# Splitting the prompt unevenly over four cores of a hybrid Mamba and MLA step

## The chip, the cores and the metric

The kernel runs on the 8 cores of one Trainium2 chip, as one program in which each core reads its role and takes its branch. The time of an execution is that of the slowest core, in microseconds (us) on the device. The four even cores compute the prompt, the four odd ones the samples; no core waits for another.

## The reference

One inference step of a decoder trunk: a Mamba-2 (SSD) layer, then a latent attention (MLA) layer that reads one compressed K/V. The prompt is 16 meta tokens and 256 tokens, 272 positions of 2048 features; the samples are 8 sequences of 4 tokens with 1024 cached positions. In float32, cut to what matters for the prompt:

```
def mamba_layer(x, ...):
    h = rmsnorm(x, norm_g)
    proj = h @ w_in                       # 2048 -> 10304: gate z, x/B/C, dt
    xbc, conv_new = causal_conv(xbc, ...) # width 4, then silu
    dt = softplus(dt_raw + dt_bias)
    y, s = ssd_chunk_scan(xs, dt, A, Bm, Cm, s, chunk)  # 64 heads of 64, state 128, 8 groups
    y = (y + xs * D_skip) * silu(z)
    y = group_rmsnorm(y) * gate_norm
    return x + y @ w_out, conv_new, s     # 4096 -> 2048

rows = [rmsnorm(a[:512]) | rope(a[512:])]       with a = rmsnorm(x) @ w_kv_a
r    = key_inv_rms(rows, w_uk)                  # per position and head
q, gate = mla_query(x, ...)                     # x -> 512 + 2048, 512 -> 16 heads of 192
o    = softmax(mask(q_lat . rows * r)) . rows @ w_uv
y    = x + (o * silu(gate)) @ w_out
```

Both the scan and the attention are causal: position t depends on positions up to t alone. Outputs of the prompt are the layer's output y for the 256 tokens, the K/V rows of all 272 positions, and the final state and convolution rows.

## The kernel before

**Who computes what.** Each of the four prompt cores computes the whole Mamba layer, the K/V rows and the key norms for all 272 positions (the scan runs through all of them), and then the queries, the attention and the output for its own 64 tokens. So the four do the same until the queries. Sixteen heads are taken as eight sets of two, the 64 queries of one head in the lower and of the other in the upper half of a 128-wide tile.

**The Mamba stage** (`mamba_stage`) keeps features on partitions and positions along the free dimension: `x`, `h`, `y` are tiles of 128 features by 272 positions. It runs over 8 groups. Per group, 10 in-blocks (4 of the gate z, 6 of x, B and C; `in_block`) multiply 16 k-tiles of `h` with one unit of weights each, and 16 out-blocks (`out_block`) of the group before multiply its 4 k-tiles of `y`, four blocks to a unit. A unit is 1 MiB: 128 partitions by 2048 float32. That makes 14 units a group, 108 in the stage (group 0 has its z blocks where the others have out-blocks; the last group's out-blocks are in the tail).

**A product** is made of three, since float32 operands are split into a high and a low part of the type fp32r (`mm3`, lines 101 to 105):

```
nc.tensor.matmul(out, a[0], b[0], start=start, stop=False)        # L103
nc.tensor.matmul(out, a[0], b[1], start=False, stop=False)        # L104
return nc.tensor.matmul(out, a[1], b[0], start=False, stop=stop)  # L105
```

Here a is the weight pair, 128 by 128, and b the pair of 272 columns.

**How a unit arrives.** There are two raw buffers, two high and two low ones. SyncE starts the transfer of unit u when both low halves of unit u-2 are made (`unit`, L472 to L479). ScalarE copies it in two halves to the high part once it has landed and the blocks of unit u-2 are done (`split`, L687). POOL subtracts to make the low part of each half (L549, in order, from unit 2 on). TensorE waits for the low half (`low_wait`) and for its bank (`bank_free`). VectorE takes each result bank away: `evac` (L829 to L844) scales by the inverse norm, `add_out` (L846 to L849) adds to `x`. Between the blocks TensorE has the scan: `pair_y` (L631), `prompt_state` (L639), the transpositions, the norm sums (L646). Their order is written out by hand.

**The tail** (`prompt_tail`) uses another supply: 42 slabs of 1 MiB in plain float32 through a ring of seven (16 of the gate and 4 of the query input, `first_slab`, L1324 and L1329; 6 of the query weights, `queries`, L1346; 16 of the output weights, `outputs`, L1433), and 13 more split units (4 out, 5 K/V, 4 for the key norms). Slab products have 64 columns of the tile `hb` as weights and 512 as columns, two at a time in the two halves of the array. They are interleaved by hand with the out-blocks, the K/V blocks and the key norms (`k_sum`, L1294). Then come the sets: `scores` (L1369, L1371), maximum, exponential (L1638), `turn_probs` (L1380), `of_rows` (L1396, L1397), `values` (L1414), `turn_gated` (L1422), `outputs`, and the residual (L1450). Two copies and two stores (L1239) end it. Query steps beside it: squares (L1626), the scale of all queries (L1759).

`build` takes the prompt program on even cores and `sample_program` on odd ones.

## Time and profile before

| | us |
|---|---|
| median of the runs | 1022.01 (1019.19 to 1088.9, 3 runs) |
| the profiled execution, its own time | 1019.04 |
| its span on cores 0, 2, 4, 6 (prompt) | 1017.0, 1014.5, 1014.0, 1014.0 |
| its span on cores 1, 3, 5, 7 (samples) | 947.2, 965.1, 937.2, 952.4 |
| TensorE busy on core 0 | 977.4 (96%) |
| POOL, VectorE, ScalarE busy | 582.8 (57%), 561.4 (55%), 529.8 (52%) |
| DMA on core 0 | 192.52 MB, mean 189 GB/s |

The profile follows one execution; the rows are core 0's where no other is named. A matmul's recorded duration overlaps that of the next, since products are pipelined, so the time that a product takes of TensorE is read from start to start. PE is TensorE's products, PEld its weight loads, PEclk the granted share of its clock. A wait in brackets behind a row names what ended it.

### The profile page before, as it was taken

The numbers are of one execution on the slowest core, as the hardware profiler recorded it, in microseconds if no ns is written. First come the engines' busy times: TensorE is split into PE (matmuls) and PEld (weight loads), VectorE is DVE, ScalarE is ACT, GpSimd is POOL, SyncE is SP. The second block draws the span as 40 slices with busy tenths as digits, with TensorE's granted clock in tenths as the row PEclk, the third lists the DMA queues.
The fourth block names the chain that finished last, engine by engine and source line by source line (L and its number), as shares of the span: only waits on it lengthen the run. The fifth ranks groups of instructions, "written<-read, shape, count | busy, mean of one in ns | idle before, by whom it ended". The sixth has DMA issues, their size and how long they took to land. (4 is left out here: it accounts for less than half of the span.)

```text
span 1017.0 us, 17688 instructions; the slowest of 8 cores (937.2 to 1017.0 us)
## 1 busy us (share of the span) xinstructions
PE 977.4 (96%) x7238; PEld 853.7 (84%) x7238; DVE 561.4 (55%) x881; ACT 529.8 (52%) x930; POOL 582.8 (57%) x242
## 2 busy tenths in 40 slices
PE   5999999999999999999999999999988999998997
PEld 5999998998999899999999999899876567766442
DVE  6782485268517752864386348626886452545300
ACT  6555566555646554655555555655684333345310
POOL 0677775876677767766785777577654335411000
PEclk9999999999999999999999999999999999999999
DMA  8256554655365445454575456455773999546281
GB/s 288 90 191 211 185 188 136 218 177 177 129 237 175 148 147 194 164 183 130 176 184 175 143 184 185 138 173 182 171 216 109 322 362 365 217 193 200 115 326 69
DMA packets 36885, 192.52 MB, mean 189 GB/s; under 512 B 6256, under 2 KB 7472, under 8 KB 16064
## 3 DMA queue, kind: packets, MB, share of 16 engines
q1 hardware_dynamic: 36800, 191.34, 56.4%
q8 instruction: 59, 0.97, 0.4%
q14 instruction: 26, 0.21, 0.1%
HBM read 187.93 MB, written 3.39 MB: 188 GB/s over the span
## 5 line engine op out<-in xcount | busy, mean ns | idle before, releaser
L549 POOL TENSOR_TENSOR p_w_lo<-p_raw,p_w_hi 128x1024 fp32r<-128x1024 f32 x214 | 525.1, 2476 | 250.9 <-ACT p_w_hi L687 222.5
L103 PE MATMUL bank<-p_h_hi,p_w_hi 128*128 128x272 f32 x1280 | 377.3, 295 | 13.2 <-DVE p_w_lo L284 11.5
L105 PE MATMUL bank<-p_h_hi,p_w_lo 128*128 128x272 f32 x1280 | 372.3, 291 | 0.0
L104 PE MATMUL bank<-p_h_lo,p_w_hi 128*128 128x272 f32 x1280 | 370.1, 289 | 0.0
L687 ACT ACTIVATE p_w_hi<-p_raw 128x1024 fp32r<-128x1024 f32 x214 | 214.5, 1050 | 223.9 <-PE bank L105 188.6
L103 PEld LDWEIGHTS bank<-p_h_hi,p_w_hi 128*128 128x128 f32 x1280 | 242.7, 190 | 14.7 <-DVE p_w_lo L284 11.5
L104 PEld LDWEIGHTS bank<-p_h_lo,p_w_hi 128*128 128x128 f32 x1280 | 243.3, 190 | 0.3
L105 PEld LDWEIGHTS bank<-p_h_hi,p_w_lo 128*128 128x128 f32 x1280 | 242.7, 190 | 0.0
L856 DVE SCALAR_TENSOR_TENSOR p_cacc<-p_cbuf,p_conv_w,p_cacc 128x272 f32<-128x272 f32 x144 | 156.2, 1085 | 18.1 <-ACT p_cacc L696 14.7
L103 PE MATMUL bank<-p_y_hi,p_w_hi 128*128 128x272 f32 x448 | 131.7, 294 | 3.1 <-DVE p_x L849 3.1
L105 PE MATMUL bank<-p_y_hi,p_w_lo 128*128 128x272 f32 x448 | 129.1, 288 | 0.0
L104 PE MATMUL bank<-p_y_lo,p_w_hi 128*128 128x272 f32 x448 | 128.6, 287 | 0.0
L1252 POOL TENSOR_TENSOR p_w_lo<-p_raw,p_w_hi 128x1024 fp32r<-128x1024 f32 x22 | 52.8, 2421 | 81.0 <-ACT p_w_hi L1553 81.0
L837 DVE TENSOR_TENSOR p_gate<-bank,p_rs 128x272 f32<-128x272 f32 x32 | 14.1, 441 | 152.4 <-PE bank L105 152.4
L849 DVE TENSOR_TENSOR p_x<-p_x,bank 128x272 f32<-128x272 f32 x112 | 48.7, 435 | 79.3 <-PE bank L105 79.2
L103 PEld LDWEIGHTS bank<-p_y_hi,p_w_hi 128*128 128x128 f32 x448 | 84.2, 188 | 9.3 <-DVE p_cbuf L844 5.3
L104 PEld LDWEIGHTS bank<-p_y_lo,p_w_hi 128*128 128x128 f32 x448 | 84.5, 189 | 0.0
L105 PEld LDWEIGHTS bank<-p_y_hi,p_w_lo 128*128 128x128 f32 x448 | 84.2, 188 | 0.0
L909 DVE TENSOR_TENSOR p_y<-p_y,p_gate 128x272 f32<-128x272 f32 x32 | 65.2, 2054 | 0.6
L734 ACT ACTIVATE p_dec<-p_cumb,p_cum_n 128x272 f32<-128x272 f32 x174 | 58.7, 400 | 0.1
L927 DVE SCALAR_TENSOR_TENSOR p_y<-p_y,p_gate_norm,p_y_rstd 128x272 f32<-128x272 f32 x32 | 32.3, 1064 | 12.2 <-ACT p_y_rstd L751 12.2
L696 ACT ACTIVATE p_cacc<-p_cbuf,p_conv_b,p_conv_w 128x272 f32<-128x272 f32 x48 | 28.8, 600 | 10.9 <-DVE p_cbuf L844 10.9
(250 smaller groups left out, 1206.4 us busy)
## 6 DMA issues: line engine op xcount, KB each, us to landing
p_raw<-in_a_units SPq DMA_DIRECT2D x111, 1024.0 KB, 5.4
t_slab<-in_b_w_in SPq DMA_DIRECT2D x20, 1024.0 KB, 15.9
t_slab<-in_b_w_out SPq DMA_DIRECT2D x16, 1024.0 KB, 7.4
p_cumb<-cum_rows SPq DMA_DIRECT2D x30, 272.0 KB, 5.8
t_slab<-in_q_units SPq DMA_DIRECT2D x6, 1024.0 KB, 7.0
p_raw<-in_kva_units SPq DMA_DIRECT2D x5, 1024.0 KB, 13.0
p_raw<-in_uk_units SPq DMA_DIRECT2D x4, 1024.0 KB, 6.4
t_w_uv<-in_w_uv SPq DMA_DIRECT2D x4, 1024.0 KB, 8.1
```

The costliest lines, as they stand in the source:

```text
L103: nc.tensor.matmul(out, a[0], b[0], start=start, stop=False)
L104: nc.tensor.matmul(out, a[0], b[1], start=False, stop=False)
L105: return nc.tensor.matmul(out, a[1], b[0], start=False, stop=stop)
L549: nc.gpsimd.tensor_tensor(w_lo[u % 2][:, c], raw[u % 2][:, c], w_hi[u % 2][:, c].bitcast(F32), ALU.subtract).then_inc(lo_done, 1)
L687: nc.scalar.activation(w_hi[u % 2][:, c], raw[u % 2][:, c], ACT.Copy).then_inc(hi_done, 1)
L696: nc.scalar.activation(cacc[:, k, :], cbuf[k % 2][:, 0:CO], ACT.Identity, bias=m["conv_b"][:, g, k:k + 1], scale=m["conv_w"][:, g, k, 0:1] ...
L734: last = nc.scalar.activation(dc[0:n, PAIR_AT[t]:PAIR_AT[t + 1]], cum_at(g, p)[0:n, e % 2, TILE_AT[t]:TOK], ACT.Relu, bias=m["cum_n"][0:n, ...
L849: nc.vector.tensor_tensor(x[:, c, :], x[:, c, :], DENSE[at["o", g, c] % 2][:, 0:TOK], ALU.add).then_inc(out_out.sem, 1)
L856: ins = nc.vector.scalar_tensor_tensor(acc, buf[:, t:t + CO], m["conv_w"][:, g, k, t:t + 1], acc, op0=ALU.mult, op1=ALU.add)
L909: nc.vector.tensor_tensor(y[:, p, :], y[:, p, :], gate[g % 2][:, p, :], ALU.mult).then_inc(y_gated.sem, 1)
L927: last = nc.vector.scalar_tensor_tensor(y[:, p, :], y[:, p, :], m["gate_norm"][:, g, p:p + 1], m["y_rstd"][:], op0=ALU.mult, op1=ALU.mult)
L1252: nc.gpsimd.tensor_tensor(w_lo[n % 2][:, c], raw[n % 2][:, c], w_hi[n % 2][:, c].bitcast(F32), ALU.subtract).then_inc(lo_done, 1)
```

## The change

The prompt is cut into four uneven parts. Each prompt core computes Mamba, K/V rows and key norms only for the positions that its queries can see:

- core 0 (`LAST_PART`, "a"): all 272 positions, and 32 queries (the last ones) in place of 64. Four heads lie side by side (WAYS 4, SETS 4); its outputs are 512 columns wide.
- cores 4 and 6 (`MIDDLE_PART`, "b"): 240 positions, 64 queries from 176 and from 112.
- core 2 (`FIRST_PART`, "c"): 144 positions, 64 queries from 48, and then, in a block of its own behind the tail (`queries_again`), 64 more from 16, of which the first 32 are taken. This second round loads all 42 slabs again, seven of them ahead at the store of the first outputs. Its steps are those of the tail in plain order, with nothing of the kv side between.

On core 2 the split products change (`dense3`): high weights take the high and the low side of b in one product of 2 x 144 = 288 columns, and low weights the high side in one of 144. The two sides are summed afterwards by VectorE (`folded`, a copy and an addition per in-block; an addition more per out-block). For this `h`, `y`, `lat` and `kv` lie with both sides next to each other. Tiles of positions are 3 on cores 0, 4, 6 and 2 on core 2 (`NT`). The sample program is as it was. The diff, cut to its core:

```diff
-TOK = N_META + SEQ
+ALL_TOK = N_META + SEQ
+LAST_PART = Part("a", ALL_TOK, 32, ALL_TOK - 32)
+MIDDLE_PART = Part("b", ALL_TOK - 32, 64, None)
+FIRST_PART = Part("c", P + N_META, 64, 48, again=N_META, wide=True)
...
+def dense3(nc, part, bank, a, b, both, start, stop):
+    if not part.wide:
+        return mm3(nc, bank[:, 0:part.TOK], a, b, start, stop)
+    sides = bank[:, 0:2 * part.TOK].rearrange("p (s t) -> p s t", s=2)
+    if not stop:
+        nc.tensor.matmul(sides, a[0], both, start=start, stop=False)
+    last = nc.tensor.matmul(bank[:, 0:part.TOK], a[1], b[0], start=False, stop=False)
+    return nc.tensor.matmul(sides, a[0], both, start=False, stop=True) if stop else last
...
-                    last = mm3(nc, DENSE[n % 2][:, 0:TOK], (w_hi[u % 2][:, c], w_lo[u % 2][:, c]),
-                               (m["h_hi"][:, j, :], m["h_lo"][:, j, :]), j == 0, j == KT - 1)
+                    both = m["h_both"][:, :, j, :] if part.wide else None
+                    last = dense3(nc, part, DENSE[n % 2], (w_hi[u % 2][:, c], w_lo[u % 2][:, c]),
+                                  (m["h_hi"][:, j, :], m["h_lo"][:, j, :]), both, j == 0, j == KT - 1)
...
+            def folded(bank, kind, g, k):
+                if not part.wide:
+                    return bank
+                if in_at[kind, g, k]:
+                    dve.wait_ge(in_out, in_at[kind, g, k])
+                v(nc.vector.tensor_copy(m["fold"][:], bank[:, TOK:2 * TOK]))
+                v(nc.vector.tensor_tensor(m["fold"][:], m["fold"][:], bank[:, 0:TOK], ALU.add))
+                return m["fold"]
...
-                nc.vector.tensor_tensor(x[:, c, :], x[:, c, :], DENSE[at["o", g, c] % 2][:, 0:TOK], ALU.add).then_inc(out_out.sem, 1)
+                bank = DENSE[at["o", g, c] % 2]
+                if part.wide:
+                    v(nc.vector.tensor_tensor(x[:, c, :], x[:, c, :], bank[:, TOK:2 * TOK], ALU.add))
+                nc.vector.tensor_tensor(x[:, c, :], x[:, c, :], bank[:, 0:TOK], ALU.add).then_inc(out_out.sem, 1)
...
+def queries_again(nc, m, psum, d, slab_in, part):
...
+            for i in range(RING_N, SLABS):
+                sp.wait_ge(slab_used, i - RING_N + 1)
+                sp.dma_start(slab_view(slab[place(i)], d, i, part), slab_of(d, i, part)).then_inc(slab_in[place(i)], 16)
+            sp.wait_ge(y_out, 2)
+            sp.dma_start(d["y_out_again"], m["y_rows"][:]).then_inc(y_stored, 16)
...
+            for i in range(FREE_AT, Q0):
+                first_slab(i)
...
+            for n in range(Q_SLABS):
+                queries(n)
+            pe.wait_ge(q_rows, 1)
+            for n in range(4):
+                turn_queries(n)
+            pe.wait_ge(q_out, 4)
+            scores(0)
+            scores(1)
+            for j in range(SETS):
+                turn_probs(j)
+                if j + 2 < SETS:
+                    scores(j + 2)
...
-        with nc.If(role < SAMPLE_CORE):
-            prompt_program(nc, psum, d, ctx, first)
+        with nc.If(role < 1):
+            prompt_program(nc, psum, d, slab_in, first, PARTS[0])
         with nc.Else():
-            sample_program(nc, sample_memory(nc), psum, d, ctx)
+            with nc.If(role < 2):
+                prompt_program(nc, psum, d, slab_in, first, PARTS[1])
+            with nc.Else():
+                with nc.If(role < SAMPLE_ROLE):
+                    prompt_program(nc, psum, d, slab_in, first, PARTS[2])
+                with nc.Else():
+                    sample_program(nc, sample_memory(nc), psum, d, ctx)
...
+QUERIES = ((240, 32), (48, 64), (176, 64), (112, 64))
+PART_OF = (LAST_PART, FIRST_PART, MIDDLE_PART, MIDDLE_PART)
```

## Rows read from the trace of the kernel before

**Rows 1.** The cores: span, and mean granted TensorE clock.

```profile
core 0: 1017.0 us, clock 0.994
...
core 3: 965.1 us, clock 0.822
```

**Rows 2.** Windows of core 0: length, busy of PE, PEld, DVE, ACT, POOL (instructions), PEclk, DMA share, GB/s.

```profile
600.00:697.00 97.00, 96.64 (x755) 91.65 (x754) 57.74 (x87) 54.61 (x93) 68.99 (x30) 1.00 0.55 168
811.00:836.00 25.00, 25.00 (x158) 15.44 (x158) 12.12 (x25) 8.02 (x12) 5.92 (x4) 1.00 1.01 344
836.00:884.00 48.00, 45.60 (x314) 36.35 (x313) 20.02 (x29) 16.38 (x26) 26.64 (x12) 1.00 0.75 286
884.00:937.00 53.00, 48.91 (x319) 34.86 (x317) 26.50 (x47) 24.49 (x56) 11.11 (x5) 0.97 0.57 210
937.00:1010.00 73.00, 70.44 (x422) 30.61 (x420) 13.06 (x33) 17.23 (x53) 0.00 (x0) 1.00 0.51 190
```

**Rows 3.** Line L615, two products a group: durations, first and last start.

```profile
L615 PE MATMUL bank<-p_xc x16: 176/182/190, 81.7 to 750.3; 128*16 128x16 f32 x16
```

**Rows 4.** Timeline of PE at the end of the Mamba stage: start, us, instruction.

```profile
786.11 0.29 PE L103 MATMUL bank<-p_y_hi_last,p_w_hi 128*128 128x272 f32 x1
...
787.11 0.28 PE L105 MATMUL bank<-p_y_hi_last,p_w_lo 128*128 128x272 f32 x1
787.48 1.94 PE L1329 MATMUL bank<-t_slab,t_hb 128*64 128x512 f32 x8
```

**Rows 5.** Timeline at the end of the kernel.

```profile
1002.37 7.09 PE L1433 MATMUL bank<-t_slab,t_ogT 128*64 128x512 f32 x32
```

**Rows 6.** Timeline of ACT, 474 to 488: three successive units' splits.

```profile
475.25 2.01 ACT L687 ACTIVATE p_w_hi<-p_raw 128x1024 fp32r<-128x1024 f32 x2 [2.95 <-DMA p_raw<-in_a_units]
...
487.05 1.06 ACT L687 ACTIVATE p_w_hi<-p_raw 128x1024 fp32r<-128x1024 f32 x1 [3.47 <-DMA p_raw<-in_a_units]
```

**Rows 7.** Timeline of POOL in the same stretch.

```profile
476.39 4.74 POOL L549 TENSOR_TENSOR p_w_lo<-p_raw,p_w_hi 128x1024 fp32r<-128x1024 f32 x2 [1.80 <-ACT p_w_hi L687]
```

**Rows 8.** Line L479, the transfers of the units: issues, and time to landing.

```profile
L479 SPq DMA_DIRECT2D p_raw<-in_a_units x108: 327/328/584, 16.8 to 763.5; - x108
...
DMA to landing us min/median/max: 4.7/5.4/7.6
```

**Rows 9.** The tile p_raw from 563 to 589: landing of its four transfers.

```profile
DMA to landing us min/median/max: 4.9/5.0/5.1
```

**Rows 10.** Timeline of PE on core 1: products of 512 columns, two consecutive L104.

```profile
401.68 0.40 PE L104 MATMUL bank<-s_uk_lo,s_a_hi 128*128 128x512 f32 x1
...
402.39 0.40 PE L104 MATMUL bank<-s_uk_lo,s_a_hi 128*128 128x512 f32 x1
```

**Rows 11.** Timeline of PE, 960 to 993: values, rows and outputs of a set.

```profile
959.90 1.09 PE L1414 MATMUL bank<-t_w_uv,t_olT 128*64 128x128 f32 x16 [0.21 <-ACT t_olT L1653]
...
968.59 1.88 PE L1396 MATMUL bank<-t_pT,t_rows_n 128*128 128x512 f32 x4
...
970.82 3.65 PE L1433 MATMUL bank<-t_slab,t_ogT 128*64 128x512 f32 x16
```

**Rows 12.** Groups by line and form, 895 to 966: busy us, mean ns | idle before.

```profile
L1759 DVE TENSOR_TENSOR t_q<-t_q,t_qss 128x1536 f32<-128x1536 f32 x1 | 2.7, 2747 | 1.1 <-ACT t_qss L1563 1.1
...
L1414 PEld LDWEIGHTS bank<-t_w_uv,t_olT 128*64 128x64 f32 x64 | 3.4, 136 | 1.0 <-ACT t_olT L1653 0.5 <-issue 0.2
...
L1626 ACT ACTIVATE t_q<-t_q 128x192 f32<-128x192 f32 x8 | 2.8, 356 | 0.1
...
L1396 PEld LDWEIGHTS bank<-t_pT,t_rows_n 128*128 128x128 f32 x16 | 2.7, 189 | 3.3 <-issue 3.1
```

**Rows 13.** Timeline of ACT, 68 to 72: the split of unit 8.

```profile
69.39 2.01 ACT L687 ACTIVATE p_w_hi<-p_raw 128x1024 fp32r<-128x1024 f32 x2 [2.71 <-DMA p_raw<-in_a_units]
```

**Rows 14.** A window of core 1, columns as in rows 2.

```profile
620.00:640.00 20.00, 12.84 (x60) 1.57 (x64) 0.00 (x0) 0.00 (x0) 0.00 (x0) 0.59 1.01 398
```

**Rows 15.** Timeline of PE at 759: the state product of a group.

```profile
759.50 2.93 PE L639 MATMUL bank<-p_xwp,p_b_n 128*128 128x512 f32 x6
```

More of the change, by code:

```diff
@@ L626, in pair_y @@
                 mix_done.wait(pe, g, 2 * p + 1)
-                for t in range(3):
+                for t in range(NT):
                     k = TILE_N[t]
@@ L636, in prompt_state @@
                 bn_out.wait(pe, g, 1)
-                xn_out.wait(pe, g, 2)
-                for t in range(3):
-                    last = nc.tensor.matmul(BN[:, :], m["b_n"][0:TILE_N[t], t, :], m["xwp"][0:TILE_N[t], t, :], start=t == 0, stop=t == 2)
+                xn_out.wait(pe, g, NT - 1)
+                for t in range(NT):
+                    last = nc.tensor.matmul(BN[:, :], m["b_n"][0:TILE_N[t], t, :], m["xwp"][0:TILE_N[t], t, :], start=t == 0, stop=t == WHOLE)
                 last.then_inc(sp_done.sem, 1)
@@ L731, in decay @@
                 dc = dec_at(g, e)
-                for t in range(3):
+                for t in range(NT):
                     n = TILE_N[t]
@@ L1101, in tail_memory, with slab_of @@
+    assert max(ends) <= m["layer_end"]
+    places = [m["h_at"], max(ends) if max(ends) + SLAB * 4 <= m["layer_end"] else free]
+    assert places[1] == max(ends) or free + SLAB * 4 <= SBUF_END, part.name
+    t["slab"] = m["slab"] + [nc.alloc_sbuf_tensor_at(f"t_{part.name}_slab{k}", [P, SLAB], F32, offset=at) for k, at in enumerate(places)]
     assert len(t["slab"]) == RING_N
     return t
-def slab_of(d, i):
+def slab_of(d, i, part):
     kind, k = FIRST_SLABS[i] if i < Q0 else (None, None)
@@ L1338, in queries @@
             def queries(n):
-                c, i = n // 2, Q0 + n
+                i = Q0 + n
                 slab_wait(pe, i)
-                for a in range(2):
-                    l = 2 * (n % 2) + a
-                    for g in range(2):
-                        at = (2 * a + g) * 512
-                        last = nc.tensor.matmul(QB[c][group(g), :], m["qaT"][:, l, :], slab[i % RING_N][:, at:at + 512], start=l == 0, stop=l == LT - 1)
+                if WAYS == 2:
+                    c, parts, wide = n // 2, (2 * (n % 2), 2 * (n % 2) + 1), 512
+                else:
+                    c, parts, wide = (0, (n,), 512) if n < LT else (1, (2 * (n - LT), 2 * (n - LT) + 1), 256)
+                for a, l in enumerate(parts):
+                    for g in range(WAYS):
+                        at = (WAYS * a + g) * wide
+                        last = nc.tensor.matmul(QB[c][group(g), 0:wide], m["qaT"][:, l, :], slab[i % RING_N][:, at:at + wide], start=l == 0, stop=l == LT - 1)
                 last.then_inc(slab_used, 1)
@@ L1819, in _ @@
             out(KV0)
-            for g in range(2):
-                last = nc.vector.tensor_copy(m["rs_two"][:, g, :], rs[:, bass.ds(first_query, Q)])
+            for g in range(WAYS if part.again is not None else 0):
+                nc.vector.tensor_copy(m["rs_again"][:, g, :], rs[:, part.again:part.again + Q])
+            for g in range(WAYS):
+                last = nc.vector.tensor_copy(m["rs_two"][:, g, :], rs[:, mine])
             last.then_inc(rs_two, 1)
```

850 lines of the change are left out of this document (606 added, 244 removed).

## The prediction

> **What bounds the kernel now.** The view of the cores comes first: the even cores, which run the prompt program, set the end (1017.0 us on core 0), while the sample cores end by 965.1 [rows 1]. The profiled run's own time is 1019.0, so 2 us lie around the span; that time is 0.3% under the median of 1022.01, and I make my sums against it. The split does not touch the sample cores, so there are 54 us to win before they become the bound.
>
> The windows by stage show a prompt core [rows 2]. In a Mamba stretch TensorE is busy 96.64 of 97 us and POOL 69, at 0.55 of the DMA engines. In the slab stretch the DMA engines are full (344 GB/s) and TensorE is full too; after that TensorE is busy again and the DMA half idle. The start of the same block in the first and last group lies 668.6 us apart, 95.5 us for each of seven periods [rows 3]. What fills them is product after product: from 786.11 to 787.11 lie eight of 272 columns, so one every 125 to 126 ns [rows 4]. The first slab product starts at 787.48 [rows 4]. From there: slabs and out units to about 836, kv to 884, heads to 937, attention to 1009.5 where the last product ends, and 7.5 us of copy, store and end [rows 2, 5].
>
> Under TensorE lies the next bound. A unit's raw buffer is free only when POOL has ended its two low halves; one unit takes ACT 2.01 us, and POOL 4.74 from 1.14 us after ACT began, so 5.9 us from start of split to a free buffer [rows 6, 7]. Then its transfer lands in 4.7 to 7.6 us, median 5.4 [rows 8]. With two buffers a unit can come every (landing + 5.9)/2. Where ACT waits for the transfer, its splits indeed start at 475.25 and, two units on, at 487.05, 5.90 each [rows 6]; in another stretch the landing is 5.0 [rows 9], which gives 5.45. Fourteen units per group are 83 or 76 us, hidden today under 95.5 of products.
>
> **Core of 240 positions (two cores).** Every split unit is 16 k-steps of three products; 108 units in the Mamba stage and 13 in the tail make 5808 products. The slope per column comes from 512 columns, 237 ns per product (three in 0.71 us) [rows 10] against 125.7 for 272: 0.46 ns a column. So 240 columns cost 111, 14 to 15 less, and 5808 x 14 = 81 us: this core ends near 936 in its span, and its supply bound of 83 us a group, just under the 86 that its products then take, doesn't hold it much. Bounds: nothing gained (1017) if a product is held by something else, such as its weights; 86 if it falls in proportion (5808 x 125.7 x 32/272).
>
> **Core of 272 positions, 32 queries.** Its Mamba stage is untouched, so its first slab stays at 787. Four ways of 32 queries halve the slab products; then the transfers bind. Stage of slabs and out units: 14.4 MB at 344 GB/s [rows 2] = 42 instead of 49 us. Heads: 53 becomes 42, since the split products (4 units, 3 x 64 x 0.126 = 24 us) and key sums stay, while query products, turns and sets halve. Attention to end: the stage of 73 us halves in scores, values and outputs (16 slabs x 1.83 = 29 us [rows 11], of which 15 go), but nine of its 16 out slabs come after buffers free, each 1.05 MB / 344 = 3.05 us, so 52. Sum 787 + 42 + 42.5 + 42 + 52 + 7.5 = 973, time 975.
>
> **Core of 144 positions, two rounds.** Its k-step is one product of 288 columns, 125.7 + 16 x 0.46 = 133 ns, and one of 144. By the slope the latter is 67, but each brings 128 columns of weights, whose load shows 189 ns against 136 for 64 columns [rows 12]: 54 per 64, so 107 for 128 when loads stream. Between 67 and 189 I take 107: 0.24 us a step, 3.9 a unit. That is below the 5.45 to 5.9 of the supply; even at 189 it is 5.2. So TensorE stops being the bound and transfer, ACT and POOL become it: they work on whole weight units, which no position makes smaller. The DVE's extra folds (10 pairs and 16 adds of some 0.25 us, 9 us a group) lie under DVE idle time: it is busy 58 of 97 us today [rows 2], and its other work shrinks with the columns; without that cover they would cost 9 us a group.
> I take 5.85 us a unit, near the tight stretch, since supply bound is what the whole stage now is. Unit 8's split starts at 69.39 in the trace after a wait for its transfer [rows 13]; in front of it some waits for TensorE and the dt chain fall away, so I put its first low half at 67. Then 99 units x 5.85 = 579 to 646, and 16 for the last blocks, the norm chain and the first out blocks (27 today, half of it small operations that shorten): first slab at 662. Slabs and out units 42 (704), kv 43 (747), heads 45 (792), attention with 64 queries 65 instead of 72.5, as 144 keys shorten scores and turns (857).
> The second round then stands alone at the end. Its first seven slabs are fetched at the store of the first outputs (1.5), begin 3.5 later, and 26 more of the 33 others must pass before the query side: 26 x 3.05 = 79, plus 2: 943. Then a chain with nothing beside it. Queries: three copies (2.1), rope (about 3.3), eight squares of 0.36 and their read of 0.19 as an estimate, a scale of 2.75, roots and four turns of about 1.9 = 19 [rows 12]; scores and exponentials of eight sets 15.5; 8 products with rows at 2.0 = 16; values 8 x 1.05 = 8.4; outputs 8 x 3.65 = 29 [rows 11]; the waits of the turns between values and outputs 6; residual and copies 4: 98, to 1041. Plus 7.5 = 1048, so a time of 1050. Slabs of the outputs are in long before. Bounds of the parts: supply 5.33 (landing 4.7) to 6.6 (7.6) a unit, of which 5.4 to 6.05 is likely as a mean (-45 to +20); chain 98 less 15 or plus 20; round's slabs 26 x 2.85 to 3.4 us.
> The Trainium skill (DMA: Bandwidth & Descriptors, Anatomy of one DMA) puts a transfer at about 2.0 us plus its bytes over 436 GB/s, for transfers issued by GpSimd; an estimate from that page is 4.4 us for 1 MiB, and the sum would then be 5.15 a unit and about 980. The trace's shortest landing is 4.7, its median 5.4 [rows 8].
>
> **Rivals.** (A) The transfers land in 5 us or less once TensorE's stage is less dense; they do so in one stretch [rows 9], and no more than one load is on its way at a time. At 4.9 a unit is 5.4, 99 x 0.45 = 45 us less: 1005; with a chain 10 shorter 995, faster by over 2%. It decides at a mean landing of 4.9. Against it: stretches with tighter spacing landed later [rows 6]. Chance 0.16.
> (B) TensorE's clock in the second round. A slab's eight products take 1.94 us [rows 4] of a 3.05 us slab period, and the query chain leaves TensorE idle for most of 19 us. On the sample core 12.84 busy of 20 us went with a granted clock of 0.59 [rows 14]. At half clock the 98 us chain, some 55 of it products, grows by up to 45, I take 25: 1075. Chance 0.08. The Trainium skill (TensorE: Matmul & The Clock Gate, What's actually happening) says the gated level is 1.2 of 2.4 GHz; here the prompt cores show 0.99 over a busy span [rows 1], so the question is whether the last 100 us stay busy.
> (C) The fast form of these products does not hold at 240 and 144 columns; no row shows one below 272. The nearest row in plain float32 is three products of 512 columns (six records) in 2.93 us [rows 15], 977 ns each, so 458 for 240 columns. Then the middle cores take 5808 x 0.33 = 1.93 ms more, about 2950 us. The 144-column product would cost 275 ns on the first core, 0.41 a step, 6.5 a unit. It decides from 145 ns a product on. Chance 0.12.
> (D) The change does not do what it says for the 240 cores: a product of 240 columns takes as long as one of 272, because its 128 columns of weights, 189 ns a load [rows 12], set its pace. These cores then end where they do now, 1014 to 1017, about 1016 us, if the 144 core is not later. Today's pace is 125.7 at 272 columns, not far over the 107 that I take for a load, which leaves that open; the slope up to 512 columns speaks against it. Chance 0.06.
>
> **How the numbers follow.** The forecast case, the 144 core bound by supply and a second round in line, has 0.58: **1050 us**, with an own range of 1018 to 1075. A measurement of this kernel tells about 2% from no change, so the bounds are 1002 and 1042. Faster: 0.14 of A and 0.04 of the forecast case = 0.18. Same: 0.02 of A, 0.17 of the forecast case and D = 0.25. Slower: 0.37 of the forecast case, B and C = 0.57. The range is 988 (A with a short chain) to 1090 (B with a landing of 6.1); C lies beyond it.
>
> **What would show it.** On the 144 core: ACT waiting for the transfer before nearly every split, split starts 5.85 apart, TensorE busy 70 to 75% of Mamba, first slab near 662, second round from 859 to 1041. On the 240 cores: three products per 333 ns, end near 936. On the 272 core: first slab at 787, end near 973. Wrong if TensorE is at 95% in the 144 core's Mamba stage (its steps cost more than 0.36), if the 240-column product takes over 126 ns, or if landings average under 5.0 us.

## The result, and the profile after

The changed kernel takes 1173.49 us in the median (1160.07 to 1195.59) against 1021.08 before; the ratio is 1.1425, with a 95% interval of 1.1276 to 1.1574. It is slower by 14%: the direction of the forecast, and the core that it named, but 123 us above its 1050 and outside its range. The chip has a faster and a slower state, and the ratio compares runs in the faster one alone, so it is not the quotient of the two medians.

The cores of the profiled execution (1160.07 us, span 1158.4), to be read against [rows 1]:

```profile
core 0: 986.4 us, clock 0.980
...
core 2: 1158.4 us, clock 0.874
core 3: 962.0 us, clock 0.805
core 4: 980.5 us, clock 0.962
...
core 6: 975.5 us, clock 0.967
```

Core 2, with 144 positions and two rounds, is alone at the end. Core 0 gained 31 us and cores 4 and 6 gained 34 and 38; none of it counts. The stages of core 2, as windows (columns as in [rows 2]): two of the Mamba stage, the slab stage, the first round's attention, the second round's score-to-output stretch.

```profile
250.00:340.00 90.00, 70.16 (x486) 63.79 (x485) 68.37 (x116) 45.70 (x83) 69.17 (x30) 0.91 0.54 193
600.00:697.00 97.00, 82.14 (x527) 74.73 (x526) 69.86 (x132) 53.95 (x100) 71.86 (x31) 0.86 0.58 172
737.00:790.00 53.00, 51.58 (x312) 30.35 (x312) 27.69 (x65) 16.84 (x28) 19.21 (x10) 1.00 0.99 346
880.00:958.00 78.00, 76.91 (x382) 30.25 (x382) 8.71 (x29) 13.80 (x46) 0.00 (x0) 0.80 0.47 168
1060.00:1151.00 91.00, 82.83 (x406) 32.67 (x404) 11.17 (x35) 14.86 (x49) 0.00 (x0) 0.79 0.30 106
```

Where [rows 2] had TensorE at 96.64 of 97 us, it is now at 70 of 90 and 82 of 97. VectorE, which was to have less to do with half the columns, is busier: 68 of 90 us against 58 of 97. The first slab product, line L1422 now, and the second round's, L2090, date the stages (durations min/median/max, first and last start):

```profile
L1422 PE MATMUL bank<-p_c_slab,t_c_hb x104: 592/592/1117, 737.7 to 826.7; 128*64 128x512 f32 x104
...
L2090 PE MATMUL bank<-p_c_slab,t_c_hb x104: 592/592/1112, 964.9 to 1013.2; 128*64 128x512 f32 x104
```

So the Mamba stage ends 76 us later than the forecast's 662. The first tail takes 220 us, to its last product at 957.7, in place of 195; from there to the end of the second round's query products it is 84 us in place of 86, and the chain behind them takes 109 in place of 98. Of the 110 us that the span is longer than forecast, 76 lie in the Mamba stage, 25 in the first tail and 11 in the last chain, less 2 in the second round's slabs.

What holds the Mamba stage shows in the timeline of core 2 at 329 to 341, in a group's out-blocks. VectorE, POOL, TensorE:

```profile
332.82 6.65 DVE L911 SCALAR_TENSOR_TENSOR p_c_cacc<-p_c_cbuf,p_c_conv_w,p_c_cacc 128x144 f32<-128x144 f32 x3
339.39 0.29 DVE L903 TENSOR_TENSOR p_c_x<-p_c_x,bank 128x144 f32<-128x144 f32 x1
```

```profile
329.74 9.56 POOL L590 TENSOR_TENSOR p_c_w_lo<-p_c_raw,p_c_w_hi 128x1024 fp32r<-128x1024 f32 x4 [4.15 <-ACT p_c_w_hi L730]
```

```profile
340.08 0.61 PE L120 MATMUL bank<-p_c_y_both,p_c_w_hi 128*128 128x288 f32 x1 [5.87 <-DVE p_c_x L904]
```

Three operations of the convolution, 0.37 us each when nothing disturbs them, take 6.65 us. They end at 334.64, 337.11 and 339.47, each 0.16 to 0.17 us behind one of POOL's subtractions (334.48, 336.94, 339.31). TensorE waits 5.87 us for the sums of its out-blocks, which stand behind them in VectorE's queue. ScalarE, whose work is also in order, stands still for the convolution:

```profile
345.87 0.45 ACT L761 ACTIVATE p_c_xc<-p_c_cacc 128x288 f32<-128x288 f32 x1 [10.39 <-DVE p_c_cacc L911]
```

The next unit had landed at 339.86; it is split only behind that operation, at 347.44, and so the transfer two units on waits too. The convolution, the three columns kept for the next step and the gate's scaling, each min/median/max over the span:

```profile
L911 DVE SCALAR_TENSOR_TENSOR p_c_cacc<-p_c_cbuf,p_c_conv_w,p_c_cacc x144: 354/369/2545, 37.1 to 699.5; 128x144 f32<-128x144 f32 x144
...
L895 DVE TENSOR_TENSOR p_c_conv_new<-p_c_fold,p_c_rs x48: 160/260/2395, 36.0 to 692.6; 128x3 f32<-128x3 f32 x48
...
L889 DVE TENSOR_TENSOR p_c_gate<-p_c_fold,p_c_rs x32: 307/1001/2468, 74.8 to 650.9; 128x144 f32<-128x144 f32 x32
```

An operation on three columns takes up to 2.4 us, as long as one of POOL's. It is so throughout: ahead of the first slab, 153 operations of VectorE on core 2 took over 0.3 us more than the least of their line and shape, and every one of them ended within 0.19 us behind the end of a subtraction on POOL. VectorE stands still until POOL's operation is over (the lock, below).

Summed over the operations of VectorE ahead of the first slab, the time above each line's own minimum is 255 us on core 2 and 199 on core 4 (called the excess below). The kernel before had it too, 174 us on core 0 ahead of its first slab, 85 of it in its convolution line:

```profile
L856 DVE SCALAR_TENSOR_TENSOR p_cacc<-p_cbuf,p_conv_w,p_cacc x144: 491/502/2647, 32.4 to 744.0; 128x272 f32<-128x272 f32 x144
```

There TensorE was the bound and did not wait for it. The change made it worse as well as visible. The gate's and the convolution's scalings read a PSUM bank before, and read the folded sum in SBUF now, so that both their sources lie in SBUF; that is 72 of the 255 us. Another 41 come from the product of `p_c_dec` with `p_c_cb` (L955), which had two sources in SBUF before as well, and 0.7 us of excess: there it did not fall under POOL's operations.

### The profile page after: what moved, and what is told of

Its sections match the earlier page's. It is cut to its first block and busy times, and to the rows that moved or that the text cites. A ratio compares the mean times of both kernels' runs of the same rounds, so it can differ in the third digit from the quotient of the medians.

```text
span 1158.4 us, 15281 instructions; the slowest of 8 cores (932.3 to 1158.4 us)
## 1 busy us (share of the span) xinstructions
PE 927.4 (80%) x5740; PEld 698.5 (60%) x5740; DVE 642.8 (55%) x1240; ACT 476.1 (41%) x943; POOL 567.3 (49%) x242
## 5 line engine op out<-in xcount | busy, mean ns | idle before, releaser
L590 POOL TENSOR_TENSOR p_c_w_lo<-p_c_raw,p_c_w_hi 128x1024 fp32r<-128x1024 f32 x214 | 510.1, 2407 | 216.1 <-ACT p_c_w_hi L730 182.2
L120 PE MATMUL bank<-p_c_h_both,p_c_w_hi 128*128 128x288 f32 x1200 | 351.2, 376 | 84.0 <-POOL p_c_w_lo L590 43.3
L120 PEld LDWEIGHTS bank<-p_c_h_both,p_c_w_hi 128*128 128x128 f32 x1200 | 252.8, 211 | 99.2 <-issue 45.0
L121 PE MATMUL bank<-p_c_h_both,p_c_w_lo 128*128 128x144 f32 x1280 | 301.8, 246 | 0.0
L730 ACT ACTIVATE p_c_w_hi<-p_c_raw 128x1024 fp32r<-128x1024 f32 x214 | 214.1, 1048 | 166.5 <-DMA p_c_raw<-in_a_units 148.5
L121 PEld LDWEIGHTS bank<-p_c_h_both,p_c_w_lo 128*128 128x128 f32 x1280 | 267.2, 212 | 0.0
L911 DVE SCALAR_TENSOR_TENSOR p_c_cacc<-p_c_cbuf,p_c_conv_w,p_c_cacc 128x144 f32<-128x144 f32 x144 | 150.2, 1043 | 19.2 <-ACT p_c_cacc L739 15.7
L120 PE MATMUL bank<-p_c_y_both,p_c_w_hi 128*128 128x288 f32 x336 | 105.9, 377 | 25.0 <-DVE p_c_x L904 19.0
L121 PE MATMUL bank<-p_c_y_both,p_c_w_lo 128*128 128x144 f32 x448 | 98.1, 262 | 0.0
L121 PEld LDWEIGHTS bank<-p_c_y_both,p_c_w_lo 128*128 128x128 f32 x448 | 90.6, 218 | 0.0
L1344 POOL TENSOR_TENSOR p_c_w_lo<-p_c_raw,p_c_w_hi 128x1024 fp32r<-128x1024 f32 x22 | 52.3, 2397 | 74.6 <-ACT p_c_w_hi L1678 74.6
L955 DVE TENSOR_TENSOR p_c_dec<-p_c_dec,p_c_cb 128x160 f32<-128x160 f32 x58 | 56.6, 1015 | 0.6 <-ACT p_c_dec L782 0.6
L122 PE MATMUL bank<-p_c_y_both,p_c_w_hi 128*128 128x288 f32 x112 | 42.1, 376 | 0.0
```

The lines of the kernel that those rows point to most:

```text
L120: nc.tensor.matmul(sides, a[0], both, start=start, stop=False)
L121: last = nc.tensor.matmul(bank[:, 0:part.TOK], a[1], b[0], start=False, stop=False)
L122: return nc.tensor.matmul(sides, a[0], both, start=False, stop=True) if stop else last
L590: nc.gpsimd.tensor_tensor(w_lo[u % 2][:, c], raw[u % 2][:, c], w_hi[u % 2][:, c].bitcast(F32), ALU.subtract).then_inc(lo_done, 1)
L730: nc.scalar.activation(w_hi[u % 2][:, c], raw[u % 2][:, c], ACT.Copy).then_inc(hi_done, 1)
L911: ins = nc.vector.scalar_tensor_tensor(acc, buf[:, t:t + CO], m["conv_w"][:, g, k, t:t + 1], acc, op0=ALU.mult, op1=ALU.add)
```

## Experiments

First slab (of core 2 unless said), unit spacing (start of a split to the next, mean of units 20 to 104) and landing (mean of the units' transfers issued from 100 to 640 us) are read the same way in all traces. All but the time comes from one profile a run; half_transfer and warm_filler were timed once:

| run | time, us | first slab | us a unit | mean landing | excess |
|---|---|---|---|---|---|
| changed kernel | 1173.5 | 737.7 | 6.41 | 5.30 | 255 |
| fold_in_psum | 1157.5 | 732.0 | 6.35 | 5.39 | 211 |
| narrow | 1402.6 | 957.3 | 8.23 | 5.27 | 170 |
| low_in_quarters | 1137.9 | 723.7 | 6.28 | 5.41 | 218 |
| both_wide | 1185.6 | 746.4 | 6.50 | 5.41 | 268 |
| half_transfer | 1133.2 | 725.9 | 6.27 | 4.23 | 271 |
| low_sliver | 989.2 | 556.1 | 4.65 | 5.76 | 9 |
| lock_kept | 1075.8 | 648.8 | 5.49 | 5.41 | 203 |
| supply_kept | 1183.6 | 762.5 | 6.57 | 8.89 | 8 |
| supply_kept_half | 1146.5 | 722.2 | 6.19 | 8.40 | 8 |
| low_on_vector | 1114.7 | 690.5 | 5.99 | 5.48 | 36 |

Single runs of the changed kernel spread by 3%, with core 2's own half-clock stretches, so a difference of 15 us in the time alone says little; the first slab moves by 3 us between like traces (737.7, 740.3 and 738.7).

The spacing can be taken apart. With two buffers, two spacings are the time from a unit's issue to the issue two units on. Means of units 20 to 104, in us:

| run, core | issue to landing | landing to split | split to low part | to next issue | half the sum |
|---|---|---|---|---|---|
| changed kernel, 2 | 5.32 | 1.50 | 5.97 | 0.03 | 6.41 |
| half_transfer, 2 | 4.28 | 2.09 | 6.07 | 0.03 | 6.24 |
| low_sliver, 2 | 5.58 | 1.30 | 2.40 | 0.03 | 4.65 |
| supply_kept_half, 2 | 8.46 | 0.07 | 2.41 | 1.46 | 6.20 |
| low_on_vector, 2 | 5.47 | 2.75 | 3.67 | 0.03 | 5.96 |
| changed kernel, 4 | 5.52 | 1.64 | 6.03 | 0.03 | 6.61 |
| low_sliver_240, 4 | 5.38 | 4.15 | 2.41 | 0.03 | 5.98 |

The prediction's sum holds all of it but the step from landing to split, the time in which a unit lies in its buffer and ScalarE does not split it: 1.50 us in the changed kernel, 127 us over these 85 units. For 43 of them ScalarE stood for a result of VectorE and for 17 for TensorE's blocks; for the rest it was at other work of its queue.

**The second round's price.** In `Part`:

```diff
-FIRST_PART = Part("c", P + N_META, 64, 48, again=N_META, wide=True)
+FIRST_PART = Part("c", P + N_META, 64, 48, wide=True)
```

> The 144-position core leaves out its second round of 64 queries (the output of the prompt's first 32 tokens is left out). If the second round is a pure addition at the end, that core's last product of the first round stays at 957.6 and it ends near 967, 191 us earlier, and the time is that of the 272-position core, about 988. If the second round's code or memory also slows what lies before it, the first slab product moves from 737.7 as well.

991.09 us, a ratio of 0.9707 (0.9679 to 0.9735); core 2 ends at 968.3 with its first slab at 740.3. The round is a pure addition of 190 us. Without it, which leaves out 32 tokens, core 0 with 987.4 is the bound.

**Where the folded sum lies.**

```diff
-                v(nc.vector.tensor_tensor(m["fold"][:], m["fold"][:], bank[:, 0:TOK], ALU.add))
-                return m["fold"]
+                v(nc.vector.tensor_tensor(bank[:, 2 * TOK:3 * TOK], m["fold"][:], bank[:, 0:TOK], ALU.add))
+                return bank[:, 2 * TOK:3 * TOK]
```

> Only the place of the folded sum changes: VectorE writes it into the unused 144 columns of the same PSUM bank, so the scaling that follows reads PSUM and SBUF in place of two SBUF tiles. Theory 1 (a VectorE operation with two SBUF sources stands still while POOL subtracts): the scaling and the three-column operation, 1267 and 981 ns in the mean, fall to about 300 and 160, 70 us of waiting in the queue of VectorE go, and the core's first slab product moves from 737.7 to 700 to 715. Theory 2 (the supply of units alone sets the Mamba stage): no change, 737. Theory 3 (TensorE's half clock sets it): no change.

The two scalings left the list of stretched operations, as theory 1 said, but the first slab moved only from 737.7 to 732.0, not to 700 to 715. The excess fell by 44 us, not 70: the operations behind them in the queue now meet POOL. The time's change is not clear of the spread.

**Three short products.** `wide=False` for core 2 (and two decisions on memory that hung on the same flag):

```diff
-FIRST_PART = Part("c", P + N_META, 64, 48, again=N_META, wide=True)
+FIRST_PART = Part("c", P + N_META, 64, 48, again=N_META, wide=False)
```

> The 144-position core takes three products of 144 columns per step, as the other cores do, without the 288-column product and without the folds. Theory 1: the two-source scalings are gone, 70 us of waits and 24 us of copies and additions less on VectorE. A step is three weight loads, 107 ns each, 0.32 us, 5.1 us a unit, still under the supply of 5.7: first slab product 695 to 715. If the 288-column product is what keeps this core fast, a unit costs 1.3 us more and the first slab comes after 800. If the short products lose the fast rate (more than 240 ns each), the stage grows by hundreds of us.

1402.6 us, a ratio of 1.3675 (1.36 to 1.3751), first slab at 957.3. The 695 to 715 of theory 1 missed; the slab came after 800, as the second case says, but not by its 1.3 us a unit. At full clock a 144-column product follows the last by 112 ns, near the 107 that was taken for its weight load, and as long as one of 240 columns takes on core 4. But the clock does not stay:

```profile
120.00:220.00 100.00, 100.00 (x465) 94.79 (x465) 32.46 (x50) 34.96 (x62) 43.34 (x19) 0.50 0.31 102
```

TensorE is busy 100 of 100 us and its granted clock is 0.50, the lower level, 1.2 GHz; 468 of the first 700 us go that way, against 144 with the 288-column product (the expectations' 147 counts a stretch past 700). Being busy with short products is not enough for the clock. That is what the 288-column form is worth here.

**Smaller operations on POOL**, all prompt cores:

```diff
-                    nc.gpsimd.tensor_tensor(w_lo[u % 2][:, c], raw[u % 2][:, c], w_hi[u % 2][:, c].bitcast(F32), ALU.subtract).then_inc(lo_done, 1)
+                    for at in (c.start, c.start + 512):
+                        s = slice(at, at + 512)
+                        last = nc.gpsimd.tensor_tensor(w_lo[u % 2][:, s], raw[u % 2][:, s], w_hi[u % 2][:, s].bitcast(F32), ALU.subtract)
+                    last.then_inc(lo_done, 1)
```

> POOL makes the low parts of the Mamba stage in operations of 512 columns in place of 1024, twice as many, on all prompt cores. Theory 1: a two-source operation of VectorE waits for the end of one POOL operation, so its waits halve (272 us over the minimum on the 144-position core to about 140, 211 to 110 on the 240-position cores); the first slab product comes 20 to 40 us earlier on the 144-position core (700 to 718) and 10 to 25 us on the 240-position cores (733 to 748 from 758). Theory 2: POOL's fixed cost is paid twice, 0.1 us or so a unit, nothing earlier, up to 10 us later. The 272-position core, whose TensorE is busy throughout, does not change by over 3 us in either.

First slab 14 us earlier on core 2 (723.7) and 13 on core 4 (745.1 from 758.4), the time's ratio to before 1.1152 (1.1122 to 1.1181) in place of 1.1425. The direction is theory 1's, the size under it: the longest wait did halve (convolution line, maximum 1476 ns from 2545), but more operations met one (the convolution line's median is 1266 ns, against 369 in the changed kernel), so that the excess fell only to 218. The gain is there on the 240-position cores as well; on core 4 the half clock before 700 us fell from 38 to 10.

**More columns for the clock.**

```diff
-    last = nc.tensor.matmul(bank[:, 0:part.TOK], a[1], b[0], start=False, stop=False)
+    last = nc.tensor.matmul(sides, a[1], both, start=False, stop=False)
```

> On the 144-position core the low weights take both sides too (288 columns in place of 144; the product of the two low parts comes in, which is right but not needed). TensorE has more to do: 0.266 in place of 0.245 us a step at full clock. Clock theory (TensorE's low use of its columns drops the granted clock to half for 147 us before 700, and the half-clock stretches set the pace where they fall): half clock before 700 falls under 60 us, and the first slab comes earlier than 737.7, by 20 us or so. Lock and supply theories: the clock has no part in it, so nothing earlier; 0 to 10 us later.

Half clock before 700 fell from 144 to 92 us and the first slab came 9 us later. More columns do raise the clock. What the clock costs this run doesn't say: the wider product also gives TensorE some 36 us more of work over 108 units (16 x 0.021 us each), against 51 us less at half clock ahead of the first slab, worth 26 at most. Another run bears on it more: supply_kept_half, below, has nearly the changed kernel's half clock ahead of the first slab (150 us against 160) and none of the lock, and there a unit is split 0.07 us after it lands. So the half clock without the lock does not hold up the units, at a spacing of 6.2.

**POOL's subtraction nearly taken away**, on core 2:

```diff
+                    s = slice(c.start, c.start + 64) if part.again is not None else c
-                    nc.gpsimd.tensor_tensor(w_lo[u % 2][:, c], raw[u % 2][:, c], w_hi[u % 2][:, c].bitcast(F32), ALU.subtract).then_inc(lo_done, 1)
+                    nc.gpsimd.tensor_tensor(w_lo[u % 2][:, s], raw[u % 2][:, s], w_hi[u % 2][:, s].bitcast(F32), ALU.subtract).then_inc(lo_done, 1)
```

> On the 144-position core POOL makes only 64 of each 1024 columns of the low parts (the rest of the low weights is left out, so that core's results are not right). POOL's subtraction falls from 2.4 to about 0.2 us, its lock of VectorE and its 4.7 us in the supply with it; a unit's supply is (5.4 + 2.3)/2 = 3.9 us, TensorE's own 3.9 becomes the bound, about 62 us a group. If POOL (lock and supply together) is what makes the stage long: first slab at 560 to 600. If the clock alone does: it stays above 700. The part of half clock shows which way round the two are coupled.

The first slab came at 556.1, 182 us earlier, under the lower end of what was expected, and core 2 ended at 972.0. The same three lines of VectorE:

```profile
L912 DVE SCALAR_TENSOR_TENSOR p_c_cacc<-p_c_cbuf,p_c_conv_w,p_c_cacc x144: 355/369/372, 39.2 to 520.6; 128x144 f32<-128x144 f32 x144
...
L896 DVE TENSOR_TENSOR p_c_conv_new<-p_c_fold,p_c_rs x48: 161/161/250, 38.3 to 516.7; 128x3 f32<-128x3 f32 x48
...
L890 DVE TENSOR_TENSOR p_c_gate<-p_c_fold,p_c_rs x32: 307/308/310, 60.0 to 488.4; 128x144 f32<-128x144 f32 x32
```

Every maximum has come down to the minimum; the excess is 9 us in place of 255. TensorE is the bound of that stage, 87 of 90 us:

```profile
250.00:340.00 90.00, 87.26 (x683) 81.19 (x682) 54.00 (x176) 64.17 (x115) 12.52 (x38) 1.00 0.69 237
```

**Half of each transfer**, on core 2:

```diff
-                sp.dma_start(raw[u % 2][:], d["a_units"][u]).then_inc(raw_in[u % 2], 16)
+                some = slice(0, UNIT // 2 if part.again is not None and u > 2 else UNIT)
+                sp.dma_start(raw[u % 2][:, some], d["a_units"][u][:, some]).then_inc(raw_in[u % 2], 16)
```

> On the 144-position core each unit's transfer brings only its first half (the second half of each unit's weights is left out). Landing falls from 5.4 to about 3.5 us, so the supply of a unit from 5.7 to 4.7. If the supply chain sets the stage: 108 x 1.0 us earlier, first slab near 640. If the lock of VectorE or the clock set it, since units come late mostly where ACT, in order, is held by VectorE's late results: 0 to 30 us earlier.

The landing fell by 1.07 us, and the supply's (landing + 5.9)/2 from 5.6 to 5.1 us a unit; the spacing went from 6.41 to 6.27 and the first slab 12 us earlier. Most of what the transfer gave was lost again behind it, where a unit now lay 2.09 us in place of 1.50 before its split. The transfer alone, which rival A turned on, is not what holds the stage.

**The lock without the supply, and the supply without the lock.** lock_kept has low_sliver's edit, and behind each sliver

```diff
+                        pool.wait_ge(zeroed, 2 * (u - 2) + n + 1)
+                        nc.gpsimd.tensor_tensor(dummy[1][:], dummy[0][:], dummy[0][:], ALU.subtract).then_inc(zeroed, 1)
```

> On the 144-position core POOL makes only 64 of each 1024 columns of the low parts (the rest is left out) and behind each does a full subtraction of 1024 columns on tiles that nobody needs. The low part is ready as early as in low_sliver, so the raw buffer is free 2.4 us earlier than in the changed kernel, but POOL is busy as long as there. If POOL's busy time counts through VectorE (operations with two SBUF sources stand still under it): VectorE's excess over its minimum returns from 9 to 200 us or more and the first slab, 556 without the extra subtractions, is back at 690 to 730. If it counts through the supply of units: POOL can serve a unit every 5.2 us, 73 us a group, first slab at 640 to 660 with the excess of no account.

Subtractions of tiles that nobody needs bring VectorE's excess from 9 back to 203 us and the first slab from 556 to 648.8. But POOL's own throughput alone would have allowed no better than 640 to 660, so that the 93 us are not told apart. supply_kept and supply_kept_half have low_sliver's edit and, in front of each transfer, another of 1 MiB or 512 KB:

```diff
+                if part.again is not None and u > 2:
+                    if u > 3:
+                        sp.wait_ge(spare_in, 16 * (u - 3))
+                    sp.dma_start(spare[:], d["a_units"][u]).then_inc(spare_in, 16)
```

> The other way round, on the 144-position core: POOL makes only 64 of 1024 columns (the rest of the low parts is left out), no extra subtraction, but in front of each unit's transfer stands another of 1 MiB to an unused tile, so that a unit lands about 8 to 9 us after its issue and units come every 5.2 to 5.7 us, as slowly as in the changed kernel. Supply theory: first slab back near 640 to 660. What is then missing to 737.7 is VectorE's standing still. If units come every 5.5 us and the stage is still 640, the supply alone is worth 85 us of the 182 and the lock the rest.

> As supply_kept, with 512 KB in front of each unit's transfer in place of 1 MiB, since there units came every 6.9 us, slower than in the changed kernel: POOL makes 64 of 1024 columns (the rest of the low parts is left out) on the 144-position core and VectorE is free. Units should come every 5.4 to 5.8 us. If the supply as such makes the stage: first slab at 650 to 675, near the 662 of the prediction's sum, and the rest to 737.7 is VectorE's standing still under POOL. If it comes at 720 or later with units at 5.6 us, the lock counts for nothing.

Both overshot. Their spacings of 6.57 and 6.19 us are longer than the changed kernel's supply of 5.6, as SyncE issued later too, so the first slabs at 762.5 and 722.2 don't say how much the lock is worth. They say something else. Without the lock the spacing is the supply's own sum: (8.46 + 2.41 from split to low part + 1.46 from there to the next issue)/2 = 6.17 against 6.19 measured. With the lock, in the changed kernel, the same sum, (5.32 + 5.97 + 0.03)/2, gives 5.66, and 6.41 is measured. Those 0.75 us a unit, some 80 us over the stage, are the part that the sum did not hold.

**The 240-position cores.** low_sliver's edit there too (`part.TOK < ALL_TOK`):

> As low_sliver, and on the two 240-position cores too (low parts mostly left out there as well). Their product of 240 columns takes 112 ns, which alone would have brought the first slab from 787 to about 715, but it came at 758.4, with 199 us of VectorE's excess. If POOL is what held these cores as well: first slab at 710 to 722 and the core's end at 925 to 945. If not: 750 to 760.

Their first slab came at 683.4, better than expected, with an excess of 7 in place of 199, and they ended at 905.1 and 902.5 in place of 980.5 and 975.5. So POOL, through the lock and the supply together, cost those cores 75 us as well. The supply alone would not have held them: transfer and low part come to (5.52 + 6.03 + 0.03)/2 = 5.79 us a unit in the changed kernel, less than the 5.98 at which units follow in this run, where TensorE is busy 89.61 of 90 us.

**Keeping TensorE busy in the second round's query chain.**

```diff
+            for _n in range(14):
+                nc.tensor.matmul(psum[2][:, 0:3 * TOK], ident[:], m["k_t"][:, 0:3, :].rearrange("p h t -> p (h t)"), start=True, stop=True)
             pe.wait_ge(q_rows, 1)
```

> In the second round of the 144-position core, 14 products of 432 columns are put behind the last query slab, where TensorE otherwise waits 10.6 us for the scaled queries; they write a bank that is written anew before it is used. Clock theory: the granted clock, 0.60 from 1036 to 1060 and 0.79 after, stays near 1, and the stretch from the first score to the last output product falls from 90.2 to about 80 us. Without an effect of the idle time before: 90 stays. The wait for the scaled queries may end up to 2 us later if the filler is too long.

Core 2's windows of the filled wait's end and of the stretch behind it:

```profile
1070.00:1080.00 10.00, 7.47 (x30) 3.96 (x28) 4.00 (x4) 1.89 (x9) 0.00 (x0) 0.95 0.06 13
1081.00:1175.00 94.00, 88.40 (x408) 35.14 (x408) 10.52 (x34) 14.28 (x48) 0.00 (x0) 0.72 0.28 103
```

The filler ran from 1063.3 to 1074.7 and brought the clock to full from 1065 to 1079. Then it fell to half for 41 us all the same, 1.9 us ahead of the first score; the stretch took 93.8 us in place of 90.2, with 53 us at half clock against 39.5 in the changed kernel. So filling the long wait is not enough. What lowers the clock there stays open: between the filler and the first score TensorE turns the queries, with 0.84 us of idle time between its steps. It is one run.

**The low part on VectorE.** From group 1 on, in the two smaller parts, POOL has nothing to do in the Mamba stage:

```diff
+            def low(u):
...
+                for n, c in enumerate(HALVES):
+                    dve.wait_ge(hi_done, 2 * (u - 2) + n + 1)
+                    nc.vector.tensor_tensor(w_lo[u % 2][:, c], raw[u % 2][:, c], w_hi[u % 2][:, c].bitcast(F32), ALU.subtract).then_inc(lo_done, 1)
...
+                    low(unit_at(g) + k + 1)
                     heads(g - 1, k)
```

> From group 1 of the Mamba stage on, VectorE makes the low parts on the 144- and the 240-position cores, in its own queue right behind the scaling of the block before; POOL is idle there. The arithmetic is the same. Two SBUF sources of 1024 columns should take VectorE some 1.1 us, 2.3 us a unit, 32 us a group. Theory (POOL's running holds VectorE, and POOL's 4.7 us a unit lengthen the supply): VectorE, 37 us a group on the 144-position core without the lock, comes to 69 of TensorE's 64 there and to 65 of 84 on the 240-position cores; first slab at 580 to 630 (737.7 in the changed kernel) and at 680 to 700 (758.4); ends at 1000 to 1050 and 900 to 925, time 1000 to 1050. Rival (VectorE simply has too much work, and POOL's help was right): first slab of the 144-position core at 730 or later.

Its line on core 2 (min/median/max):

```profile
L1062 DVE TENSOR_TENSOR p_c_w_lo<-p_c_raw,p_c_w_hi x196: 1205/1219/1227, 91.3 to 676.6; 128x1024 fp32r<-128x1024 f32 x196
```

1114.66 us, a ratio to before of 1.0941 (1.0897 to 1.0984) in place of 1.1425. All of the work is done, with POOL idle, and core 2's first slab is 47 us earlier, at 690.5. That is short of the 580 to 630 expected, and the 240-position cores gained 4 us, not 60. In its queue VectorE now stands in wait for ScalarE's high part, and TensorE for VectorE's sums behind it: on core 2 TensorE's idle time before the out-blocks, ended by `p_c_x`, is 35.7 us, where it was 19.0, and a landed unit lies 2.75 us before its split, where it lay 1.50.

**The same on all prompt cores:**

> As low_on_vector, on the 272-position core too. TensorE is busy throughout its Mamba stage, so its end stays at 982 to 992 in either theory; VectorE there has about 35 + 32 us of work in 95. If VectorE becomes late on this core, its first slab moves from 788.9 by more than 5 us. The time stays that of the 144-position core.

Core 0 went from 985.6 to 1035.1 us, with its clock from 0.984 to 0.959: a miss. Moving the subtraction costs the TensorE-bound core 50 us, 47 of them ahead of its first slab, although VectorE's excess falls there from 174 to 28. VectorE waits 70 us in its queue for ScalarE's high parts; that this is the reason is argued and not shown. The time, 1113.16, is core 2's.

**Together**: quarters, fold in PSUM and both_wide:

> The three together: low parts in quarters, the folded sum in PSUM, low weights by both sides. Clock theory and lock theory, adding up: first slab of the 144-position core at 690 to 705 in place of 737.7, that core's end 1100 to 1115, the time about 1110 to 1125. If the gains overlap, the first slab stays near the 723.7 of quarters alone.

1135.31 us in the median, the first slab at 717.3: the gains overlap, and nothing here comes near the kernel before. With low_sliver, where core 2's low parts are left out, 989.21 us shows what the split would give if that core's Mamba stage were bound by TensorE.

## Why the prediction was wrong

The step that failed is the one on the core of 144 positions: that transfer, ACT and POOL "become" the bound at 5.85 us a unit, and that VectorE's extra folds "lie under DVE idle time". The supply itself was sized well: the changed kernel's transfers and low parts come to 5.66 a unit, and without the lock the same kind of sum agrees with the spacing (6.17 and 6.19). But a unit took 6.41, because VectorE, with its results in TensorE's and ScalarE's way, stands still while POOL subtracts, and landed units wait for it. Of the 76 us by which the Mamba stage is longer than forecast, 57 are this spacing over 99 units (6.42 against 5.85), 11 a later start (the first low half of unit 8 at 78 in place of 67) and 8 the last blocks.

The rows for it were there before the result: the convolution line's mean of 1085 ns for 272 columns (the page's 156.2 us for 144 operations), when its own minimum is 491, and TensorE did not wait for it. I read VectorE's 58 busy of 97 us as work. Some 22 us a group of it were waits (174 over eight groups), and the prediction took POOL's 69 of 97 as a cost of the supply alone.

The Trainium skill (SBUF — State Buffer, SBUF: two separate sides) says that VectorE and GpSimd share a pair of ports, held by one instruction at a time, and that an operation of VectorE with two SBUF inputs contends with one of GpSimd that reads SBUF. By that rule the folds, which turn PSUM sources into SBUF ones, were a loss to be counted ahead. The trace agrees: 2.4 us for three columns, and 161 ns once POOL was short. But the folds are the smaller part: fold_in_psum took 44 us of excess away and moved the first slab by 6; the convolution met the lock before the change too.

How the 182 us that low_sliver gave back divide between the lock and POOL's time in the supply is settled only within bounds. The lock can be worth at most the wait between landing and split, 0.75 us a unit or some 80 us. The shorter low part takes 3.57 us off two spacings, and TensorE then becomes the bound. What is shown: the transfer is worth little (half_transfer, 12 us), the excess goes and comes with POOL's subtractions, and taking them off POOL with all work done gives 47 us.

Point by point:
- Core 0 kept its Mamba stage (first slab at 788.9 for 787) and ended at 986.4 for 973. The 13 us lie in the tail; I made no run on them.
- The 240-column product follows the last by 112 ns, for 111 forecast. That is luck in part: the 144-column product takes 112 as well, so the slope from 512 to 272 columns, which gave the 111, does not go on below 240. The core ended near 978 for 936, because its waits on VectorE were put at nothing. With most of the low parts left out it ended near 904, 32 under the forecast; where these 32 come from is open.
- The 288- and the 144-column product take 246 ns together at full clock, for 240 forecast. What the forecast left out of the Mamba stage is that the clock falls there: 144 of the first 700 us at half. narrow and both_wide show that it rises with the columns of a product, low_sliver that it rises when the waits go (24 us at half in 556). What it costs beside the lock is not measured.
- The second round: slabs 84 us for 86, the query chain 18 for 19. Its terms as written add up to over 20, and the bounds of the supply should be 5.3 and 6.75 in place of 5.33 and 6.6; neither changes the account. Scores to last output took 90 for 79, at a granted clock of 0.79. Rival B had that as its place and cause, TensorE's clock in the second round, with 25 us; it took 11. warm_filler shows that filling the idle query chain does not bring the clock back. The first tail's 25 us lie beside the same sign, 0.80 with TensorE busy 77 of 78 us; no run separates them from the rest.
- Rival A (landings of 5 us or less) could not have decided: at 4.23 us only 12 us came. Rival C (the fast form of the products does not hold) is out: 112 ns at 240 and at 144 columns. Rival D is out as stated, since 240 columns take less than 272. But a floor such as it suspected is there: 240 columns take no longer than 144, 112 ns.

## What to carry to other kernels

Where an engine stops being the bound, look for what its fullness had covered, not only for the next engine's busy share: compare each line's mean with its minimum, since waits inside an operation count as busy. Operations of VectorE with both sources in SBUF stood still under POOL's subtractions here, so a sum that is folded into SBUF to save TensorE time changes the class of everything that reads it. A chain of waits is best taken apart hop by hop: the hop that no sum named was the one that was missing. And the width of a product is more than its time: at the same 112 ns a product, 240 columns ran at full clock and 144 at half, although TensorE was busy throughout in both.

## What was unexpected of the hardware

- VectorE and POOL: an operation of three columns took 160 ns alone and up to 2395 beside POOL's 2.4 us subtractions, and all 153 stretched operations ended within 0.19 us behind a subtraction's end; 255 us of such time in 738, and 9 with POOL's operations cut to 64 columns. POOL's own mean moved little (2407 ns here, 2476 before).
- TensorE's granted clock was 0.50 over 100 us in which it was busy for all 100, with products of 144 columns, each behind its own load of 128x128 weights (112 ns each at full clock). With 272 columns before it was 1.00 at the same busy share [rows 2], and with 240 columns, also 112 ns each, 1.00 in low_sliver_240, as this window of its core 4 shows (columns as in [rows 2]):

```profile
250.00:340.00 90.00, 89.61 (x783) 86.88 (x782) 34.67 (x87) 53.74 (x87) 10.57 (x31) 1.00 0.53 194
```

- A subtraction of 128 by 1024 into fp32r takes VectorE 1.22 us and POOL 2.4.
